# Products read by nothing in the norms' joints, and splits of tiles in pairs

**Profiler page.** The page is one execution under the profiler, slowest core; times in us unless marked ns, Lnnn a source line. Parts: engine busy times, 40 slices in busy tenths (PEclk is TensorE's granted clock), DMA queues, the critical chain, the costliest instruction groups (busy, mean ns, idle before and its releaser), DMA issues.

```text
span 2680.8 us, 42201 instructions
## 1 busy us (share of the span) xinstructions
PE 2549.6 (95%) x17840; PEld 2253.2 (84%) x17840; DVE 1557.8 (58%) x2669; ACT 1224.1 (46%) x2026; POOL 165.0 (6%) x216
## 2 busy tenths in 40 slices
PE   5999999999999998989989999999999999988999
PEld 3876777776777776878889999998899899976999
DVE  2344435435555555454668877667666665766665
ACT  4234434334333334363555564455544544455543
POOL 0000000000000000000000011010100100034100
PEclk8999999999999999999999999999999999999999
DMA  7224522222444443233445555543365456430654
GB/s 242 84 89 157 165 86 87 79 94 95 142 141 159 140 157 111 93 104 106 133 163 180 184 173 197 189 158 126 126 205 187 141 194 204 161 111 27 194 184 132
DMA packets 337387, 382.12 MB, mean 143 GB/s; under 512 B 7408, under 2 KB 301296, under 8 KB 337200
## 3 DMA queue, kind: packets, MB, share of 16 engines
q1 hardware_dynamic: 334656, 370.37, 42.6%
q0 software_dynamic: 2544, 9.06, 1.0%
HBM read 378.36 MB, written 1.05 MB: 142 GB/s over the span
## 4 chain that ended last, share of the span: by engine, by line
PE 83%; DVE 7%; ACT 7%; DMA 1%; issue 1%; POOL 1%; SPq 0%; POOLq 0%; ACTq 0%; DVEq 0%
PE PS L1290 22%; PE PS L1292 22%; PE PS L1291 21%; DVE WL L1993 2%; PE PS L1340 2%; PE PS L1327 1%; PE PS L1328 1%; PE PS L1329 1%; ACT WH L1664 1%; PE PS L1425 1%; PE PS L1358 1%; DMA RAWB<-in_w_ada 1%; PE PS L1307 1%; PE PS L1311 1%; PE PS L1349 1%
## 5 line engine op out<-in xcount | busy, mean ns | idle before, releaser
L1993 DVE TENSOR_TENSOR WL<-RAWB,WH 128x1024 fp32r<-128x1024 f32 (+2 forms) x613 | 733.8, 1205 | 552.1 <-ACT WH L1664 551.1
L1290 PE MATMUL PS<-AH,WH 128*128 128x256 f32 (+1 forms) x2912 | 909.2, 312 | 6.2 <-DVE WL L1993 6.2
L1292 PE MATMUL PS<-AH,WL 128*128 128x256 f32 (+1 forms) x2912 | 898.4, 309 | 0.0
L1291 PE MATMUL PS<-AL,WH 128*128 128x256 f32 (+1 forms) x2912 | 896.5, 308 | 0.0
L1664 ACT ACTIVATE WH<-RAWB 128x1024 fp32r<-128x1024 f32 (+2 forms) x613 | 625.2, 1034 | 302.5 <-PE PS L1292 187.5
L1290 PEld LDWEIGHTS PS<-AH,WH 128*128 128x128 f32 x2912 | 547.3, 188 | 60.8 <-issue 22.9
L1292 PEld LDWEIGHTS PS<-AH,WL 128*128 128x128 f32 x2912 | 548.4, 188 | 31.0
L1291 PEld LDWEIGHTS PS<-AL,WH 128*128 128x128 f32 x2912 | 548.7, 188 | 29.8 <-issue 0.8
L1290 PE MATMUL PS<-BH,WH 128*128 128x256 f32 (+1 forms) x1440 | 452.2, 314 | 0.8 <-DVE WL L1993 0.8
L1292 PE MATMUL PS<-BH,WL 128*128 128x256 f32 (+1 forms) x1440 | 440.5, 306 | 0.0
L1291 PE MATMUL PS<-BL,WH 128*128 128x256 f32 (+1 forms) x1440 | 439.1, 305 | 0.0
(11 more groups left out here) (310 smaller groups left out, 2765.7 us busy)
## 6 DMA issues: line engine op xcount, KB each, us to landing
RAWB<-in_f_in SPq DMA_DIRECT2D x88, 1024.0 KB, 5.2
RAWB<-in_w_in SPq DMA_DIRECT2D x52, 1024.0 KB, 5.1
RAWB<-in_w_ada SPq DMA_DIRECT2D x48, 1024.0 KB, 5.5
RAWB<-in_w_up SPq DMA_DIRECT2D x44, 1024.0 KB, 5.2
RAWB<-in_f_out SPq DMA_DIRECT2D x40, 1024.0 KB, 5.1
RAWB<-in_w_down SPq DMA_DIRECT2D x20, 1024.0 KB, 5.4
RAWB<-in_sb_qkv SPq DMA_DIRECT2D x12, 1024.0 KB, 5.1
RAWB<-in_w_out SPq DMA_DIRECT2D x8, 1024.0 KB, 5.2
```

The source lines that it names most:

```text
L1290: pe.matmul(out, h, xh[:, 0:T], start=k == 0, stop=False)
L1291: pe.matmul(out, h, xl[:, 0:T], start=False, stop=False)
L1292: i = pe.matmul(out, l, xh[:, 0:T], start=False, stop=k == g.kt - 1)
L1993: dve.tensor_tensor(c.part("WL", p), c.raw(p.slab)[:, k0:k1, c0:c1], c.part("WH", p).bitcast(F32), ALU.subtract).then_inc(up("lo", ("lo", ...
```

**Old kernel.**

| | before |
|---|---|
| median of 3 runs | 2678.43 us (2677.65 to 2684.6) |
| the profiled execution's own time | 2682.57 us |
| its span in the trace | 2680.8 us |
| mean granted TensorE clock | 0.983 of full speed |
| TensorE products busy | 2549.6 us, 95% of the span |
| VectorE busy | 1557.8 us, 58% |
| ScalarE busy | 1224.1 us, 46% |
| chain that ended last | TensorE 83%, VectorE 7%, ScalarE 7% |

**Reference program.**

```python
def rms_norm(x, g, eps=NORM_EPS):
    xf = x.astype(jnp.float32)
    y = xf * lax.rsqrt(jnp.mean(xf * xf, axis=-1, keepdims=True) + eps)
    return (y * g.astype(jnp.float32)).astype(x.dtype)

# first block, each layer (the context likewise in layer 0)
a_x = modulate(rms_norm(h_x, g_mix[l]), sh1, sc1)
y_x, y_c = mixer(a_x, a_c, w_in[l], ...)      # ends in merge(...) @ w_out
h_x = h_x + gt1 * y_x
f_x = modulate(rms_norm(h_x, g_ffn[l]), sh2, sc2)
h_x = h_x + gt2 * conv_ffn(f_x, w_up[l], conv_w[l], conv_b[l], w_down[l])

# second block, each layer
h = h + 0.5 * _swiglu(_rmsnorm(h, ffn1_norm[layer]), ...)
hn = _rmsnorm(h, mix_norm[layer])
h = h + (stick-breaking mixer, or in layer 1 _nsa_mixer(hn, kvs, w_in, ...))
h = h + 0.5 * _swiglu(_rmsnorm(h, ffn2_norm[layer]), ...)
# behind layer 0, read by layer 1's mixer:
kv = _rmsnorm(h, kv_norm) @ w_kv
```

**Modification.** A step `busy` takes a PSUM bank and puts n products of 256 columns on TensorE, ones by the table of constants; nothing reads the result. It stands ahead of the output projection of the first block's mixer (5 and 3), behind each of NormPlan's four sums (8, 8, 8 and 4), and behind the sum of one EarlyNorm, `mix_norm1` (5). `kv_split` now makes two tiles in one call: both multiplications, then both low parts.

```diff
+    def busy(self, n, *id):
+
+        b = self.banks.take()
+        self.add("busy", id, n=n, b=b)
+        self.banks.give(b, ("busy",) + id)
...
         for k in range(8):
             self.add("yh", (l, k), n=T)
+        self.busy(5 if T == 512 else 3, "merged", l)
...
     def kv_split(self, k):
-        m = self.tmps.take()
-        x = ([("kv_norm",)], 256, 256)
-        self.add("nmul", ("kv_norm", "ffn1_norm1"), n=k, t=m, x=x)
-        self.add("nlow", ("kv_norm",), n=k, t=m, x=x[1:])
-        self.tmps.give(m, ("xlo", "kv_norm", k))
+
+        ms, x = [self.tmps.take(), self.tmps.take()], ([("kv_norm",)], 256, 256)
+        for i in range(2):
+            self.add("nmul", ("kv_norm", "ffn1_norm1"), n=k + i, t=ms[i], x=x)
+        for i in range(2):
+            self.add("nlow", ("kv_norm",), n=k + i, t=ms[i], x=x[1:])
+            self.tmps.give(ms[i], ("xlo", "kv_norm", k + i))
...
-        for k in range(8):
+        for k in range(0, 8, 2):
             self.later(5 + k // 2, lambda k=k: self.kv_split(k))
...
             plan.add("rstd", (self.name,), b=self.b, n=self.T, x=plan.rs_was)
             plan.banks.give(self.b, ("sd", self.name))
+            plan.busy(8 if self.T == 512 else 4, self.name)
...
         plan.add("xroot", (name,), b=b, x=(was, self.first))
+        if name == "mix_norm1":
+            plan.busy(5, name)
         plan.banks.give(b, ("xroot", name))
...
+        elif kind == "busy":
+            for f in s.b.was:
+                on.wait_ge(*at(*f))
+            for _ in range(s.n):
+                t = pe.matmul(c.bank(s.b)[:, 0:256], ones, c.m["CC"][:, 0:256], start=True, stop=True)
+            t.then_inc(up("acc", ("busy",) + id), 1)
```

**Forecast.** The touched stretches were taken as bound by a chain, not by TensorE alone. Products' 4.8 us if every dip goes, about 3 us at 6 chances in 10, plus 1.5 us for splits made 4.5 us: 2674 us, between 2666 and 2681 us.

**Effect.** Change in run time: -0.47%.

The changed kernel takes 2670.7 us, the median of 17 runs (2665.09 to 2678.2), against 2683.63 us for 17 runs of the kernel before (2676.38 to 2687.1). The ratio is 0.9953 with a 95% interval of 0.9945 to 0.9962, about 12.6 us less. A second set of times, taken later beside other kernels, gave 0.9966 (0.9954 to 0.9978), about 9.1 us less. So the gain is real, and the two sets put it near 9 and 13 us. Gains in us are worked out from the ratios, so they can differ by a microsecond or two from the difference of the medians. Runs of one kernel scatter by some 10 us, nearly as much as the gain, so a difference of two single traces must be read stretch by stretch.

What follows compares the result with a forecast made beforehand.

Steps and rivals of the forecast that it cites:

- About half of VectorE's waits comes through: Splits two at a time: of VectorE's 3.9 us in eight waits for ScalarE, about half, 1.5 us, is gained.
- The forecast's price of a product: Each added product of 256 columns takes about 0.22 us at full clock, estimated from the pair of 1.12 us.
- Eight fill part of the idle time and delay nothing: First block's second norm: eight products fill 1.8 us of TensorE's 4.88 us idle; gain capped at 2 us by VectorE's pace.
- the third norm: The second block's first norm: the added products gain nothing, by the cap of VectorE's pace.
- the fourth norm: The second block's second norm: the added products gain 0.8 us, by the cap of VectorE's pace.
- the last block's first queries: Products at the queries' norm gain 1 us of the dip in TensorE's clock to 0.72.
- The products before the output projection gain nothing: Ahead of the output projection the added products stand in idle time and gain nothing.
- The way to a slower kernel: Clock falls all the same; 41 products, partly at half clock, push real ones back about 9 us, to 2687 us.

**Why the prediction was right in its range and wrong in its steps.**

The forecast was 2674 us, 2666 to 2681 us, from a gain of 4.5 us off the 2678.43 us of three runs: 3 us for the products by way of TensorE's clock, and 1.5 us for the splits. It gave 0.18 to faster by over 0.3%. The kernel took 2670.7 us, 0.47% less than the 2683.63 us of the kernel before. The range held in part by luck: it reached from 12 us faster to 3 us slower than those three runs, and 17 runs put the kernel before 5.2 us above them. The gain itself, 9 to 13 us, was two to three times the forecast's, and its parts were weighed the wrong way round.

**The main cause is the order of VectorE's work in the splits.** Before, VectorE multiplied one tile, waited 0.48 us for ScalarE to round it, took the low part, and did the same again; with the two multiplications first, the rounding of the first runs beneath the second. With this alone and no added product the kernel took 2676.41 us against 2683.0, 6.2 us less (ratio 0.9977, 0.9968 to 0.9985), the largest part that any run isolates. In all five traces that have the new order the stretch of the splits, 2113 to 2153 us of the kernel before, is 4.26 to 4.29 us shorter; in the two others with the old order it is the same to 0.01 us.

**"About half of VectorE's waits comes through" was the mis-sized term.** The forecast took 1.5 us of VectorE's 3.9 us of waits for ScalarE in that stretch, under half and with no reason given for the share. Nearly all of it came through: the splits of weights that TensorE waits for stand behind the tiles in VectorE's queue, and their distance fell by some 0.9 us in each of four rounds, from 5.61 to 4.70 us in the first, 3.6 us in all. The remaining 0.6 us of the 4.26 us go with the granted clock at the end of the stretch: 0.83 from 2134 to 2144 us of the kernel before and at the same place in the two other traces with the old order, 1.00 there in all five with the new one. What the clock is worth there was not isolated. VectorE is busy for 58% of the whole span, yet its hand-offs to ScalarE and back set the pace here. The Trainium skill, Perfetto Trace Analysis, section Optimization Strategy, says that a kernel can have regimes in which the most-contended engine changes over time. By busy time the rounds do not show it: of the 30 us from 2110 to 2140 us of the kernel before TensorE was busy for 25.15 us and VectorE for 19.04 us. The waits do: TensorE waited 4.8 us there for VectorE's low parts.

**The forecast's price of a product was half of what one takes.** It read 0.22 us each from the last sum's 1.12 us, taking a pair of records for two products. It is one product in two instructions (82 more records for the 41 products): eight took 3.62 us at full clock, 0.45 us each. The Trainium skill, FP8 and Floating Point Precision, section TensorE Precision Notes, counts four passes through the array for true FP32. By that page a product of 256 columns would be an estimated 4 x 256 / 2.4 GHz = 0.43 us, and the trace agrees.

**"Eight fill part of the idle time and delay nothing" failed.** The products behind the first block's norms raised the count of TensorE's work that ScalarE's first tile waits for, and that wait grew from 0.95 to 2.16 us behind the second and the third sum. At the third norm (one of the two that the forecast places in the second block), where it had neither gain nor loss, 1.0 to 1.2 us were lost in all four traces with the products there. At the second, for which it had 2 us, the change's two traces are 0.10 and 0.19 us longer than before: to the wait came that the clock still fell, to 0.72 from 617.4 to 621.4 us. In the two runs with the same products and the old splits it stayed at 1.00 there, and the norm was 0.94 and 0.93 us shorter. With the products moved behind the point where ScalarE takes the count, and the clock at 1.00 too, the wait was 0.95 us again, and the second norm was 2.16 us shorter than before, the third 0.22 us; the three traces with no products there have 0.00, -0.18 and -1.23 us at the second. So a held clock is worth some 1 to 2 us there, up to what was forecast, by one trace with no added wait, and the missed step was a dependency that the products brought along: 1.2 us lie between 0.94 and 2.16 us, as much as the wait grew.

At the fourth norm 0.8 us were forecast and 0.4 us won in the four traces with the products as built, 0.7 us with them moved. At the first, 1 us was forecast and none shows: from the start of the last sum to the end of the 48 products of the lead it took 24.9, 24.9, 25.0, 25.8 and 27.4 us in the five traces with these products, and 24.9, 24.9 and 27.4 us in the three without. As built, no gain of the norms' products shows in the times: with them alone the kernel took 2684.61 us against 2683.0, and the change without them 2671.25 us beside 2673.35 us with them.

**At the last block's first queries the step was right and its 1 us too small.** The stretch is 1.5 to 1.6 us shorter than in the kernel before in all five traces with the five products there, and in the two later ones without them 0.93 and 1.24 us longer than in the kernel before, so the products are worth 1.5 to 2.9 us by the trace one compares with. The products stand in TensorE's idle time and nothing waits for them, as this timeline of TensorE in the kernel before, and then in the changed one, shows:

```profile
2358.70 0.59 PE L1366 MATMUL PS<-SQ,CC 128*128 128x256 f32 x2
2362.98 1.22 PE L1544 MATMUL PS<-SQ,CC 128*128 128x256 f32 x2 [3.68 <-ACT SQ L1922]
```

```profile
2350.38 2.32 PE L1376 MATMUL PS<-CC 128*128 128x256 f32 x10
2354.24 0.70 PE L1562 MATMUL PS<-SQ,CC 128*128 128x256 f32 x2 [1.54 <-ACT SQ L1940]
```

The idle time fell from 3.68 to 1.54 us, the next product from 1.22 to 0.70 us, and the granted clock of the stretch behind rose from 0.72 to 1.00.

**"The products before the output projection gain nothing" holds against the one trace of the kernel before and not in general.** There the clock happened to stay at 1.00 through TensorE's wait of 3.09 us. In both later traces without these products the first projection's stretch is 1.6 us longer, with a granted clock of 0.72 behind that wait (559 to 565 us) in one and 0.57 (563 to 567 us) in the other; in all five with them it is within 0.02 us of before. So they take away a loss that came in two of three traces without them.

**The way to a slower kernel**, all 41 products exposed for 9 us, did not come about, though a product cost twice the price behind these 9 us: with all of them and the old splits the kernel took 2679.89 us against 2683.0.

What stays open: the first set of times says 12.6 us, the second 9.1, the two halves of the change 8.6. No stretch accounts for the 12.6 us; the traces locate 4.3 us in the splits, about 1.6 us at the queries and up to 1.6 us at the first projection, less 1 us at the third norm. What the products ahead of the second output projection are worth was not isolated.

**What to carry to other kernels.**

Where an in-order engine waits a fixed time for another engine's answer again and again, put the next item's first step ahead of the answer, and price it by the distance between the instructions that others wait for, not by the engine's busy share. Filling idle time to hold the clock paid here where the filler delayed no count that someone waits for, and did not where it did or where another engine set the pace; look up who waits for the same semaphore. And before the difference of two traces is put down to a change, look at the stretches that the change cannot reach: here they differ by 5 us and more.

**What the runs showed of the hardware.**

Low stretches of TensorE's clock come and go between runs of one kernel. The changed kernel's two traces, in the same stretch at the end of the second block's first mixer, which the second trace reaches 5.0 us later (busy time and count of each engine, granted clock, DMA; first trace, then second):

```profile
1876.00:1901.00 25.00, 19.51 (x131) 17.80 (x130) 13.02 (x24) 10.08 (x16) 0.00 (x0) 0.80 0.26 85
```

```profile
1881.00:1906.00 25.00, 19.35 (x149) 17.60 (x148) 14.33 (x27) 12.22 (x20) 0.00 (x0) 0.93 0.30 97
```

The granted clock is 0.80 in one and 0.93 in the other, a mean of the levels 2.4 and 1.2 GHz, with TensorE busy for 19.5 and 19.4 of 25 us. The Trainium skill, TensorE: Matmul & The Clock Gate, section What's actually happening, calls the number of slow products variable from run to run, by the phase at the kernel's start. The two traces show such a variation 1.9 ms into a kernel. What a product that holds the clock is worth is therefore a mean over runs, and not what one trace shows.
